# Eight expert passes over one weight stream: which pass sits in the run-time loop, and in what order the units come

**Profiler page.** The page is one execution under the profiler, slowest core; times in us unless marked ns, Lnnn a source line. Parts: engine busy times, 40 slices in busy tenths (PEclk is TensorE's granted clock), DMA queues, the critical chain, the costliest instruction groups (busy, mean ns, idle before and its releaser), DMA issues.

```text
span 1894.5 us, 37495 instructions
## 1 busy us (share of the span) xinstructions
PE 1778.2 (94%) x16926; PEld 1408.6 (74%) x16926; DVE 560.5 (30%) x1341; ACT 232.1 (12%) x495; POOL 11.6 (1%) x24
## 2 busy tenths in 40 slices
PE   6998899999999999989998999988999999899996
PEld 4876688878888788878887877755666666689753
DVE  1245431269990324443234100000111000200103
ACT  0121121020000221213103000000000000000002
POOL 0000000000000000000000000000000000000000
PEclk9999999999999999999997999999999999999999
DMA  9424433357863332211364999999999999999893
GB/s 387 176 103 169 180 112 135 134 201 309 307 251 152 134 123 103 90 49 68 121 258 167 397 420 420 419 420 421 420 421 420 421 421 421 421 373 365 317 422 160
DMA packets 73760, 511.87 MB, mean 270 GB/s; under 512 B 9347, under 2 KB 10819, under 8 KB 12037
## 3 DMA queue, kind: packets, MB, share of 16 engines
q1 hardware_dynamic: 72964, 508.88, 67.6%
q0 software_dynamic: 640, 0.66, 0.1%
HBM read 507.80 MB, written 1.70 MB: 269 GB/s over the span
## 4 chain that ended last, share of the span: by engine, by line
PE 49%; DMA 7%; SPq 4%; DVE 2%; issue 1%; ACT 1%; ACTq 0%; DVEq 0%
PE bank L661 13%; PE bank L1242 9%; DMA area<-in_moe 7%; PE bank L1234 7%; PE bank L1284 4%; SPq L562 4%; PE bank L1267 3%; PE bank L1045 3%; PE bank L1256 2%; PE bank L1295 1%; PE bank L1084 1%; PE bank L885 1%; PE bank L845 1%; PE bank L869 0%; PE bank L875 0%
## 5 line engine op out<-in xcount | busy, mean ns | idle before, releaser
L661 PE MATMUL bank<-hT,area 128*128 128x256 f32 (+1 forms) x2080 | 462.0, 382 | 2.4 <-DVE hT L1715 2.1
L661 PEld LDWEIGHTS bank<-hT,area 128*128 128x128 f32 (+1 forms) x2080 | 391.8, 190 | 64.9 <-issue 7.1
L1242 PE MATMUL bank<-area,mixer 128*64 128x256 f32 x2240 | 252.9, 380 | 19.2 <-DMA area<-in_moe 19.2
L1710 DVE TENSOR_TENSOR hT<-hT,bank 128x256 f32<-128x256 f32 (+1 forms) x154 | 61.1, 397 | 681.6 <-ACT hT L1642 562.8
L1242 PEld LDWEIGHTS bank<-area,mixer 128*64 128x64 f32 x2240 | 166.0, 137 | 110.3 <-issue 44.8
L1234 PE MATMUL bank<-mixer,area 128*64 128x96 f32 x3584 | 158.0, 247 | 7.8 <-issue 6.9
L1234 PEld LDWEIGHTS bank<-mixer,area 128*64 128x64 f32 x3584 | 151.2, 137 | 11.8 <-issue 11.8
L1284 PE MATMUL bank<-area,hT 128*64 128x512 f32 x560 | 127.2, 596 | 7.9 <-DMA area<-in_moe 7.4
L661 PEld LDWEIGHTS bank<-mixer,area 128*128 128x128 f32 x896 | 103.3, 192 | 7.0 <-issue 7.0
L661 PE MATMUL bank<-mixer,area 128*128 128x128 f32 x896 | 104.7, 275 | 0.0
L1284 PEld LDWEIGHTS bank<-area,hT 128*64 128x64 f32 x560 | 39.0, 137 | 71.8 <-issue 67.6
(11 more groups left out here) (319 smaller groups left out, 1457.6 us busy)
## 6 DMA issues: line engine op xcount, KB each, us to landing
area<-in_moe SPq DMA_DIRECT2D x336, 1024.0 KB, 24.8
area<-in_mix SPq DMA_DIRECT2D x62, 1024.0 KB, 4.9
area<-in_ada SPq DMA_DIRECT2D x48, 1024.0 KB, 5.6
area<-in_dense SPq DMA_DIRECT2D x33, 1024.0 KB, 7.0
cst<-in_cst SPq DMA_DIRECT2D x1, 2239.5 KB, 19.9
xT<-in_xT SPq DMA_DIRECT2D x1, 1024.0 KB, 16.5
out_yT<-xT SPq DMA_DIRECT2D x4, 256.0 KB, 2.2
mixer<-in_wbB SPq DMA_DIRECT2D x2, 256.0 KB
```

Of the source, the lines that this page charges most:

```text
L661: last = mm(out, a, b, start=(n == 0), stop=(n == len(pairs) - 1), **kw)
L1242: last = mm(out[64 * g:64 * g + 64], x[:, c, 64 * g:64 * g + 64], m8(tiles[g])[:, c, :], start=(c == 0), stop=(c == KC - 1))
L1710: mul = lambda o, a, b: v.tensor_tensor(o, a, b, ALU.mult)
```

**Starting point.**

- median of three runs (lowest to highest): 1896.45 us (1893.84 to 1897.12)
- the profiled execution, its span: 1896.26 us, 1894.5 us
- TensorE matmul busy (PE): 1778.2 us, 94%
- VectorE, ScalarE busy: 560.5 us, 232.1 us
- expert tiles: 336 of 1024.0 KB, first issued at 964.0 us, last at 1838.5 us
- GB/s in 40 slices of 47.4 us, from slice 21 on: 258 167 397 420 420 419 420 421 420 421 420 421 421 421 421 373 365 317 422 160
- last stretches, 1800 to 1860 us and 1860 to 1894 us: 421 GB/s, 64 GB/s

**Computes.**

```python
logits = (xt @ P['moe_router'][i]).astype(F32)
top_v, top_i = lax.top_k(logits, TOP_K)
w = jax.nn.softmax(top_v, axis=-1)
gates = jnp.sum(w[..., None] * jax.nn.one_hot(top_i, N_EXPERTS, dtype=F32), axis=1).astype(h.dtype)
out = jnp.zeros_like(xt)
for e in range(N_EXPERTS):
    y = (jax.nn.silu(xt @ P['moe_w_gate'][i, e]) * (xt @ P['moe_w_up'][i, e])) @ P['moe_w_down'][i, e]
    out = out + gates[:, e:e + 1] * y
```

**Change tried.** The loop's necessary trip becomes rank 7 in 64 places, as two halves of its hidden features (7 narrow units), and it comes last. Rank 2 becomes a static pass of 96 places with the token-major down product. The five static passes stand in two lanes, wide (passes 0, 2, 4) and narrow (1, 3), and one list says from which lane the next unit comes. Selections, gathers and the adding back of a pass are placed between units by that list. The list of what can spill is longer (up to all tokens). One semaphore counts used tiles in place of four. At the start the router products and the turning of the tokens are interleaved, the copy of the residual (`keep_x`) and the gates come later, and only the gather of pass 0 stands before the first unit.

```diff
-PASSES, LOOPED = [(0,), (3, 4), (1,), (5, 6), (7, 7)], 2
-BEFORE, AFTER = [[0, 1], [2, 3]], [[4]]
+PASSES, LOOPED = [(0,), (3, 4), (1,), (5, 6), (2,)], 7
+LANES = [[0, 2, 4], [1, 3]]
+LANE_ORDER = [0] * 5 + [1, 0, 0] * 4 + [1, 0, 1] + [0, 1] * 13 + [0, 1] + [0, 1] * 8 + [0] * 6
+BY_FEATURE = 0
+CHOSEN, PREPARED = {2: 12, 3: 28, 4: 33}, {2: 14, 3: 30, 4: 42}
...
+        SOON = [[(0, 2, 3)], [(1, 0, 6), (1, 1, 7)], [(1, 2, 2)]]
...
+        lanes = [iter([(q, i) for q in lane for i in range(EXPERT_UNITS)]) for lane in LANES]
+        UNITS = [next(lanes[n]) for n in LANE_ORDER]
+        LOOP_UNITS = EXPERT_UNITS // 2
...
-                    if places(q) < P:
-                        down_features(YBANK[q], u % 2, tiles[0], *ends, done)
+                    if q == BY_FEATURE:
+                        down_features(YBANK[q], u % 2, tiles[0], *ends)
                     elif is_wide(q):
-                        down_wide(YBANK[q], u % 2, tiles[0], *ends, done)
+                        down_wide(YBANK[q], u % 2, tiles[0], *ends, places(q))
...
-                for q in range(2):
-                    for part in range(3):
-                        prepare_part(q, part, [[6, 7, 3], [4, 5, 2]][q][part])
-                run(BEFORE, UNITS_BEFORE)
...
+                for part in range(2):
+                    prepare_part(0, part, 6 + part)
+                static_passes()
+                for b in range(4):
+                    back(4, b, BACK_BANKS[b])
+                pe.wait_ge(sem("moe_added"), ALL_ADDED)
                 with pe.Fori(0, over_passes(pe)) as j:
                     looped_pass(j)
-                run(AFTER, UNITS_AFTER)
...
                 def looped_pass(j):
-                    N = EXPERT_UNITS
+                    N, x = LOOP_UNITS, xg[LOOP_XG]
                     pe.wait_ge(sem("moe_loop_sel"), j + 1)
                     for half in range(2):
-                        last = gather_half(sel[0], half, 6 + half, LW)
+                        last = gather_half(sel[1], half, LOOP_YBANK + half)
...
+                        pe.wait_ge(sem("moe_loop_hid"), j * N + (i + 1))
+                        turn_hidden(par).then_inc(sem("moe_loop_turned"), 1)
                         if i + 1 < N:
+                            two_strips(out[:, TW:2 * TW], x, loop_tiles(i + 1, 1, j))
+                        pe.wait_ge(sem("moe_loop_hidT"), j * N + (i + 1))
+                        down_narrow(LOOP_YBANK, par, loop_tiles(i, 2, j), i == 0, i == N - 1)
...
+                if n != 2:
+                    keep_x(n)
...
             def experts():
+                for half in range(2):
+                    act.wait_ge(sem("hN_done"), half + 1)
+                    for st in range(2):
+                        last = af(hN[:, st, 512 * half:512 * half + 512], bank[4 + 2 * st + half][:, :], ACT.Copy)
+                last.then_inc(sem("hN_ready"), 1)
                 act.wait_ge(sem("gap_ready"), 1)
                 af(gap[:, 0, :], gap[:, 0, :], ACT.Exp).then_inc(sem("gap_exp"), 1)
+                keep_x(2)
```

More of the change, by code:

```diff
@@ L301, in build_program @@
         gap, key, sorted_key, orderf, crowded = cut(2, 2), cut(NE), cut(NE), cut(NSP), cut(NSP)
[L302 to L306, removed]
+        ranked, product, excess = cut(NE, NE), cut(2, NE, NE), cut(2, NSP)
+        cut = carver(cst, CST["mask0"][0] + 4 * P, CST["mask0"][0] + P)
+        rank, gspill, spill_at = cut(NSP), cut(2, NSP), cut(max(2 * OVER * NSP, NSP * NSP))
+        spill = shaped(spill_at[:, 0:2 * OVER * NSP], (2, OVER, NSP))
+        sooner = shaped(spill_at[:, 0:NSP * NSP], (NSP, NSP))
+        SOON = [[(0, 2, 3)], [(1, 0, 6), (1, 1, 7)], [(1, 2, 2)]]
+        XG, YSB, YBANK = [0, 1, 2, 3, 0], [0, 1, 0, 1, 0], [4, 6, 4, 6, 4]
+        LOOP_XG, LOOP_YSB, LOOP_YBANK, BACK_BANKS = 1, 1, 6, [3, 2, 0, 1]
         block = ctx.enter_context(nc.Block())
@@ L381, in is_wide @@
             return len(PASSES[q]) == 1
-        def pass_units(q):
-            return EXPERT_UNITS if len(set(PASSES[q])) == len(PASSES[q]) else EXPERT_UNITS // 2
         def unit_tiles(q, i, k):
[L389 to L395, removed]
+            return [(r, i, k) for r in PASSES[q]]
@@ L396, in tile_order @@
+        def tile_order(units, tiles):
+            out = tiles(units[0], 0) + tiles(units[0], 1)
             for n, u in enumerate(units):
                 if n + 1 < len(units):
-                    out += unit_tiles(*units[n + 1], 0) + unit_tiles(*units[n + 1], 1)
-                out += unit_tiles(*u, 2)
-            return out
[L402 to L419, removed]
@@ L420, in build_program @@
-        tile_at = {t: n for n, t in enumerate(TILES_BEFORE + TILES_AFTER)}
+                    out += tiles(units[n + 1], 0) + tiles(units[n + 1], 1)
+                out += tiles(u, 2)
+            return out
+        lanes = [iter([(q, i) for q in lane for i in range(EXPERT_UNITS)]) for lane in LANES]
+        UNITS = [next(lanes[n]) for n in LANE_ORDER]
+        assert len(UNITS) == len(PASSES) * EXPERT_UNITS
+        LOOP_UNITS = EXPERT_UNITS // 2
+        TILES = tile_order(UNITS, lambda u, k: unit_tiles(*u, k))
@@ L421, in build_program @@
+        LOOP_TILES = tile_order(list(range(LOOP_UNITS)), lambda i, k: [(i + h * LOOP_UNITS, k) for h in range(2)])
+        N_TILES, N_LOOP = len(TILES), len(LOOP_TILES)
+        assert N_TILES % MOE_RING == 0 and N_LOOP % MOE_RING == 0
+        tile_at = {t: n for n, t in enumerate(TILES)}
         loop_at = {t: n for n, t in enumerate(LOOP_TILES)}
@@ L423, in build_program, with part_at, back_at, added_before @@
         narrow_at = {u: n for n, u in enumerate([u for u in UNITS if not is_wide(u[0])])}
[L425 to L441, removed]
-        def wait_used(eng, q, i, k):
-            after = (q, i) in UNITS_AFTER
-            tiles = TILES_AFTER if after else TILES_BEFORE
-            eng.wait_ge(used_sem(k, after), nth_of_kind(tiles, tiles.index(unit_tiles(q, i, k)[-1])))
+        def wait_used(eng, q, i, k):
+            eng.wait_ge(sem("moe_used"), tile_at[unit_tiles(q, i, k)[-1]] + 1)
+        ENDS = [unit_at[(q, EXPERT_UNITS - 1)] for q in range(len(PASSES))]
+        SUMMED = ENDS[BY_FEATURE] + 1
+        TAKEN = {q: ENDS[q] + (2 if q == BY_FEATURE else 1) for q in range(4)}
+        RETURNED = {q: TAKEN[q] + 1 for q in range(4)}
+        def part_at(m):
+            return [(q, m - a) for q, a in PREPARED.items() if 0 <= m - a < 3]
+        def back_at(m):
+            return [(q, m - a) for q, a in RETURNED.items() if 0 <= m - a < 4]
+        assert all(len(part_at(m)) + len(back_at(m)) <= 1 for m in range(len(UNITS)))
         added, n = {}, 0
-        for g in BEFORE + AFTER:
-            for e in [(q, "y") for q in g] + [(q, b) for q in g for b in range(4)]:
+        for m in range(len(UNITS)):
+            for e in [(q, "y") for q in TAKEN if TAKEN[q] == m] + back_at(m):
                 n += 1
                 added[e] = n
+        for e in [(4, "y")] + [(4, b) for b in range(4)]:
+            n += 1
+            added[e] = n
         ALL_ADDED = n
+        def added_before(m):
+            return sum(TAKEN[q] < m for q in TAKEN) + sum(len(back_at(k)) for k in range(m))
+        def taken_before(m):
+            return 6 + sum(len(part_at(k)) for k in range(m))
         def by_feature(rows):
@@ L600, in _ @@
                 for n, (i, k) in enumerate(LOOP_TILES):
[L601 to L623, removed]
+                    sp.wait_ge(sem("moe_used"), j * N_LOOP + (N_TILES + n - MOE_RING + 1))
+                    moe_load(n % MOE_RING, expert, i, k, sem(f"full{MOE_SLOTS[n % MOE_RING]}"))
             for c in range(4):
@@ L1168, in expert_mixer @@
                                       start=(c == 0), stop=(c == KC - 1))
[L1169 to L1174, removed]
+                    if c == KC - 1:
+                        last.then_inc(sem("logits_done"), 1)
+                    if c % 2 == 0:
+                        continue
+                    for m in (c - 1, c):
+                        for st in range(2):
+                            last = nc.tensor.transpose(bk(4 + 2 * st + m // 4, 4, P)[:, m % 4, :],
+                                                       hT[:, m, P * st:P * st + P], ident)
+                    if c in (3, 7):
+                        last.then_inc(sem("hN_done"), 1)
                 pe.wait_ge(sem("member_ready"), 1)
@@ L1215, in prepare_part, with one_strip @@
                     if part < 2:
-                        last = gather_half(sel[q % 2 if q < 4 else 1], part, out, places(q))
+                        last = gather_half(sel[q % 2], part, out, places(q))
                     else:
-                        last = turn_selection(selg[q % 2 if q < 4 else 1], out, places(q))
+                        last = turn_selection(selg[q % 2], out, places(q))
                     last.then_inc(sem("moe_prepared"), 1)
-                def one_strip(out, x, tile, done):
+                def one_strip(out, x, tile):
```

(147 more changed lines are left out.)

195 lines of the change are left out of this document (63 added, 132 removed).

**Forecast.** The prediction took the expert stage as bound by weight-tile transfers, except rank 2's looped pass, paced by TensorE. Its terms, -23 + 8 - 4 + 2 = -17 us off 1896.45, gave about 1879 us, range 1864 to 1892.

**Effect.** The kernel now needs 0.7% less time.

The changed kernel takes 1883.89 us, the median of four runs (1881.87 to 1884.41), against 1896.78 us (1893.84 to 1898.47) for the kernel before: 12.9 us less, a ratio of 0.993 with the 95% interval 0.9915 to 0.9945. The profiled execution took 1884.41 us, with a span of 1882.6 us.

What follows compares the result with a forecast made beforehand.

Steps and rivals of the forecast that it cites:

- 23 us of missing transfer: Looped pass of rank 2, 1660 to 1800 us: transfers below 421 GB/s lack 23 us; most should come back by mixing.
- 8 of them charged as lost again: Late expert stage: 8 us of lost transfer for longer down products, six wide units together and the loop's entry.
- 11 us of extra down products: Rank 2's down product, feature-major to token-major: 2.9 to 3.7 us a unit, 11 us more TensorE work.
- 4 us at the start: Start of the expert stage: residual copy and exponential, 3.9 + 1.3 us, leave the chain to the first gather; 4 us won.
- Moving the second gather behind the first units: Start of the expert stage: pass 1's gather moves, but TensorE still pays it while pacing the transfers; brings nothing.
- 2 us for leaving the loop before the last norm: End of the expert stage: leaving the loop directly before the last norm costs an estimated 2 us.

**Why the prediction was right.**

The prediction was 1879 us, range 1864 to 1892, and faster: 23 us of transfer to win back, 8 of them lost again, 4 us won at the start and 2 lost at the end. Measured were 1883.9 us against 1896.8. Direction and range held; the step of 12.9 us was 4 us smaller than the 17 forecast.

**The main cause is the order of the units: rank 2's 14 wide units no longer run by themselves but among narrow ones.** Weight transfers bound the stage. A wide unit asks for three tiles of 1 MB, 7.5 us of transfer at 420 GB/s, but kept TensorE for 8.8 us in the looped pass (122.8 us for 14 units; 7.9 us of each are products); a narrow unit asks for six tiles, 15 us, and keeps TensorE for 10.9 us. By themselves the wide units held the transfers to 359 to 378 GB/s in pieces of 20 us. Among narrow ones the two needs average out, a pair asking for 22.5 us of transfer and some 20 us of TensorE, and the transfers ran at 418 to 422 GB/s from 1100 to 1760 us. Four kernels with the start and the final loop of the changed one separate the order from the form of rank 2's down product, which is either token-major (eight instructions of 512 columns a unit) or feature-major (64 instructions of 96 columns a unit, the sums turned at the end):

| rank 2's units | token-major down | feature-major down |
|---|---|---|
| by themselves | 1898.8 us | 1896.2 us |
| among narrow units (token-major: the changed kernel) | 1883.9 us | 1879.9 us |

The order is worth some 15 us in either column, and with the units by themselves the kernel takes as long as the kernel before, whether a run-time loop runs them or not. Not all of that is lost while they run. By themselves and token-major they lacked 6.9 us of transfer from 1700 to 1760 us, and 19.4 us were lost from 1760 to 1800, mostly in the pause on entering the loop right behind them. What the units would cost alone with a shorter pause behind them was not tried. The Trainium skill ("DMA: Bandwidth & Descriptors", section Where 436 GB/s comes from) gives 435 GB/s as the ceiling of the ports of the on-chip memory: the 420 seen here is close to it. The same section of the Trainium skill says that for transfers between device memory and on-chip memory a limit of about 358 GB/s per core binds, half of what a memory stack gives to its two cores; here the one core that ran the kernel held 420 over 600 us, and the measurement decides.

**23 us of missing transfer, 8 of them charged as lost again.** The prediction put all of the 23 us that the kernel before lacked between 1660 and 1800 us down to rank 2's units running alone, and charged 8 us for six wide units that still stand together, the longer down products and the loop's entry. The net of 15 us was near: the transfer lost late in the stage fell from 23.0 to 9.1 us, and the 9.1 us lie where the charge put them, on entering the loop behind the six wide units. What it overlooked is that the kernel before had such a dip as well, 8.2 us on entering its last pass, and that it is part of the 23 us; only the other 15 us fell while rank 2's units ran. The two dips are alike in size, not in make: before, 14 wide units stood ahead of a pause of 11 us in which TensorE used no tile; after, six stood ahead of one of 18 us, because the loop's gather now lies in it. What a pause costs depends on what ran ahead of it. Units slower than their transfers let tiles gather in the ring of 14 slots, so that fewer are left to fill in the pause. With the wide units spread to the end the dip was 3.7 us, though the pause was 23 us, and the kernel took 1878.8 us; with the feature-major down product it was 5.2 us and the kernel took 1879.9 us. And ahead of the looped pass of the kernel before, behind mixed units, TensorE used no tile from 1639 to 1657 us while the transfers from 1600 to 1660 us stayed at 420 GB/s. That pause may have been paid for later, for the looped pass fell short from its first units on, 358 GB/s from 1660 to 1670 us; no run separates this.

**11 us of extra down products.** The prediction counted 11 us more TensorE work for rank 2's token-major down product and, charging 8 us for it and two other causes together, took part of it to be hidden. That was right: TensorE's busy time rose by 13.0 us while the span fell by 11.9, and with the feature-major product in the changed order the kernel gained 4.0 us, as much as its dip lost (9.1 to 5.2 us). These 4.0 us, and the 5.1 us of the spread order, are near the limit of what the runs resolve: the intervals of both ratios (0.9891 to 0.9924 and 0.9871 to 0.9923) overlap that of the changed kernel (0.9915 to 0.9945).

**4 us at the start.** The prediction took the copy of the residual and the exponential, 5.2 us, out of the chain to the first gather and counted 4 us. The mechanism was right, the size too high. The first gather came 3.0 us sooner, not 5.2: once the copy and the exponential are out of the chain, the router products, now between turnings of tokens, and the slot numbers take their place. The first narrow unit came 2.2 us sooner. With the whole start put back the kernel took 1885.8 us, 1.9 us more, with overlapping runs. Moving the second gather behind the first units brought little, as forecast: the first unit came 6.8 us sooner, and by the first narrow unit 4.6 of that were spent again.

**2 us for leaving the loop before the last norm.** This price came from no row, and its size was near by luck. From the last landing to the end it took 31.6 us against 30.1. In the chain the way from the last addition in the loop to the norm took 0.2 us. Most of the rest is the norm's first 16 product instructions, 5.6 us against 4.3, at a granted clock of 0.70 against 1.00: part of that stretch ran at the lower level of 1.2 GHz, after 5 us in which TensorE was busy for 2.9 us. The kernel with rank 2 by itself and token-major left its loop in the same way, took 4.3 us for these, at a granted clock of 1.00, and 30.3 us in all.

The terms as measured, each from one profile, are -23.0 + 9.1 - 2.2 + 1.5 = -14.6 us. The two profiled executions differ by 15.0 us from the last mixer's output projection to the end, a mark that lies ahead of the expert stage; the medians differ by 12.9 us, with an interval of 10 to 16 us. The 2 us between the two were not resolved.

**What to carry to other kernels.**

Where a stage is bound by a stream of weights, mix units that need much transfer for their arithmetic with units that need little, one by one; an average over the stage can look balanced while each part alone is bound by something else. At every change of phase ask how full the prefetch ring is when it comes: it covers a pause of the consumer only by the slots that are still to be filled when the pause begins, so the units just ahead of the pause should be those that wait for transfers. Work that is hidden in the mixed stretch is paid again where its units stand together.

**What the runs showed of the hardware.**

TensorE's own pace in a row of units of many small products (64-column weights, 96 columns moving, 192 product and as many load instructions a unit) was not always the sum of the products. With rank 2's units in a row a unit took 9.0 us for 7.9 us of products, static, and 8.8 us in the run-time loop, with gaps of 0.3 to 1.3 us in which nothing that the profile shows was waited for. Where an addition of rows stood between them (four larger instructions), or narrow units, the gaps were mostly absent. They do not belong to such rows as such: at the start of the stage, in the kernel with the start put back, four down products of the same form began at 1036.85, 1044.77, 1052.69 and 1060.61 us, 7.9 us apart, without a gap. What makes them stays open.

Single profiles can be shifted against each other long before the place of the change. The output projection of the last mixer began at 960.10 us in the kernel before and at 963.19 us after, though ahead of it the change touches only a table of constants (2235.5 KB loaded for 2239.5); in the other runs, which load the smaller table too, it began between 959.50 and 961.49 us. The granted clock of the first 40 us differs as well: 0.96 before, 0.88 after, and 0.96, 0.91 and 0.87 where the projection began at 959.50, 960.74 and 961.49 us. The lower clocks go with the later starts, but not in strict order, so the clock at the start is not shown to be all of it. Measured from that projection to the end, the changed kernel is 15.0 us shorter (919.4 against 934.4 us), not the 11.9 us of the spans. The Trainium skill ("TensorE: Matmul & The Clock Gate", Part 1) says that the number of products that run at the lower clock at the start of a kernel differs from run to run; the clocks of 0.87 to 0.96 in these profiles agree.

A down product of 512 columns took the same with 96 rows of output as with 128, 3.6 us for the eight instructions of a unit in both chains, so fewer places saved TensorE nothing in the token-major form.
